# Taking out the products of ones by ones between the norms of a six-stage transformer kernel

## The chip, the cores and the metric

The kernel runs on one core of one Trainium2 chip. The metric is the device time of one execution in microseconds (us). A core has five engines with a program each: PE multiplies matrices (PEld is its loading of the stationary operand), DVE, ACT and POOL work on vectors, SP issues transfers.
## The reference

The input is 256 tokens of 1024 features. Four blocks follow each other, each with a norm ahead of it, and the first two mixers and both MLPs have a second norm behind them. Every norm divides by the root of the mean square over the features:

```python
def rms_norm(x, g):
    xf = x.astype(jnp.float32)
    y = xf * lax.rsqrt(jnp.mean(xf * xf, axis=-1, keepdims=True) + EPS)
    return (y * g.astype(jnp.float32)).astype(x.dtype)

for layer in range(DEPTH):              # mixer A + MLP, then mixer C + MLP
    h = rms_norm(x, norm_mix_pre[layer])
    ...
    x = x + rms_norm(m, norm_mix_post[layer])
    h = rms_norm(x, norm_mlp_pre[layer])
    x = x + rms_norm(sq_relu_mlp(h, mlp_w1[layer], mlp_w2[layer]), norm_mlp_post[layer])
...
for layer in range(DEPTH):              # layer AB, then layer CD, 16 more tokens
    hn = rms_norm_2(h, norm_g[layer])
    out = layer_ab(hn, ...) or layer_cd(hn, ...)
    h = h + out
return rms_norm_2(h[:, PAD_FRONT + N_META:], final_g)
```

The mixers are attentions of several kinds between projections. Nothing in the reference corresponds to the products that the change is about.

## The kernel before

Features lie on the 128 partitions (8 tiles of 128), tokens along the row, 256 of them or 272. A weight matrix comes in tiles of 128 by 128. A transfer brings 16 tiles; ACT rounds 8 of them at a time ("half") into `weights_high` (line 664), DVE subtracts to get `weights_low` (line 1066), and four halves have room. The activations are split in the same way into `operand_high` (ACT, line 710) and `operand_low` (DVE line 1118 for even tiles, POOL line 2331 for odd ones). So each weight tile takes three products on PE, all recorded under line 1775: high by high, low by high, high by low.

Every engine's program is written out in one order, stage by stage: mixer A, MLP 0, mixer C, MLP 1, mixer AB, mixer CD, final norm. At a norm, PE has little to do. ACT squares the residual, DVE adds pairs of squared tiles (line 1108), and PE multiplies a matrix of ones by the four sums of pairs (`pre_stats`, `psum<-squares,ones`), which adds over the partitions. ACT and DVE make the root out of that (ACT lines 695 and 697, DVE lines 1098 to 1104), DVE scales the residual (line 1121), ACT and DVE split it, and the first product of the next stage waits for `operand_low` of tile 0. That first projection (`products_together`) takes the feature tile as its outer loop, so that it can begin as soon as one tile is split. Behind mixer A, mixer C and the MLPs there is also the norm of the branch (`post_stats`), which goes ahead of `pre_stats` in the same way.

`keep_clock(b, n)` gives PE n products of the 128 by 128 matrix of ones by itself, into a bank that nothing reads then. In the profile they are `psum<-ones` of line 1803, two records for each product, since one in this type takes two passes. They wait for no semaphore but the one that the ones are set. In mixer A, where the kernel starts, ACT's order is: round two halves, root, split the activations (`round_h`), then the next halves (`weights.upto(SPLITS // 2)` ahead of the root, `weights.upto(SPLITS)` behind `round_h`).

Of the kernel before, what the change touches and what calls it, by code (L numbers as in the profile page):

```python
# [14 lines left out]
P = 128  # L15
# [447 lines left out]
class Tiles:  # L463
# [123 lines left out]
    def bank(self, b, n=1):  # L587
        return self.psum[:, 512 * b:512 * (b + n)]
# [39 lines left out]
PRE_BANK = {"a": 6, "mlp0": 2, "c": 6, "mlp1": 2, "ab": 6, "cd": 6, "final": 6}  # L628
PRE = {name: n for n, name in enumerate(PRE_BANK)}
POST_BANK = {"a": 4, "mlp0": 0, "c": 4, "mlp1": 0}  # L630
# [1138 lines left out]
def tensor_program(nc, t, sig):  # L1769
    pe, s, plan = nc.tensor, sig.s, sig.plan  # L1770
    bank = t.bank
    w = WeightReader(nc, t, s, plan)

    def matmul(out, lhs, rhs, start, stop):
        return pe.matmul(out, lhs, rhs, start=start, stop=stop, skip_group_check=True)  # L1775
# [7 lines left out]
    def operand(ks, toks):  # L1783
        return [(t.h_high[:, k, toks], t.h_low[:, k, toks]) for k in ks]

    def wait_free(*group):
        before = sig.banks.before[group]
        if before is not None:
            pe.wait_ge(*sig.emptied(*before))

    def wait_emptied(name, n):
        for i in range(n):
            pe.wait_ge(*sig.emptied(name, i))

    def wait_h(norm, k):
        if k % 2:
            pe.wait_ge(s.h_low_pool, 4 * PRE[norm] + (k + 1) // 2)
        else:
            pe.wait_ge(s.h_low_dve, 4 * PRE[norm] + k // 2 + 1)

    def keep_clock(b, n):
        for _ in range(n):
            pe.matmul(bank(b)[:, 0:P], t.ones[:, :], t.ones[:, :], start=True, stop=True)  # L1803

    def product(out, xs, group=(), before=None):
        for k, x in enumerate(xs):
            weight = w.take()
            if before is not None:
                before(k)
            ins = multiply(out, weight, x, k == 0, k == len(xs) - 1)  # L1810
            w.finished(ins, *(group if k == len(xs) - 1 else ()))

    def project(name, n_tiles, xs, width, before=None):

        per = 512 // width
        for g in range((n_tiles + per - 1) // per):
            wait_free(name, g)
            b = bank(sig.banks.bank[name, g])
            n = min(per, n_tiles - g * per)
            for m in range(n):  # L1820
                product(b[:, m * width:(m + 1) * width], xs, (name, g) if m == n - 1 else (), before)

    def products_together(name, outs, xs, ready):
        for k, x in enumerate(xs):
            ready(k)
            for n, (out, first) in enumerate(outs):
                ins = multiply(out, w.take(), x, k == 0 and first, k == len(xs) - 1)
                w.finished(ins, *(name if (k, n) == (len(xs) - 1, len(outs) - 1) else ()))

    def project_tokens(name, xs, firsts, n_cols):  # L1830

        for i in range(len(firsts)):
            wait_free(name, i)
        per = (n_cols + P - 1) // P
        for k, (xh, xl) in enumerate(xs):
            wh, wl = w.take(per)
            for i, first in enumerate(firsts):
                toks = slice(first, first + P)
                ins = multiply(bank(sig.banks.bank[name, i])[:, 0:n_cols], (xh[:, toks], xl[:, toks]),
                               (wh[:, 0:n_cols], wl[:, 0:n_cols]), k == 0, k == len(xs) - 1)  # L1840
            w.finished(ins, *((name,) if k == len(xs) - 1 else ()))

    def pre_stats(norm, k, toks):
        pe.wait_ge(s.pre_paired, 4 * PRE[norm] + k // 2 + 1)
        ins = matmul(bank(PRE_BANK[norm])[:, 0:toks.stop - toks.start], t.ones[:, :], t.sq[:, k, toks], k == 0, k == KD - 2)
        if k == KD - 2:
            ins.then_inc(s.pre_summed, 1)
# [5 lines left out]
            ins.then_inc(s.post_summed, 1)  # L1853

    def after_branch(norm, following, toks):
        keep_clock(POST_BANK[norm] + 1, 10)
        for k in range(0, KD, 2):
            pre_stats(following, k, toks)
        keep_clock(PRE_BANK[following] + 1, 10)

    def out_project(norm, n, banks):
        for pair in range(KD // 2):
            for m in range(2):
                product(bank(banks[pair])[:, m * SEQ:(m + 1) * SEQ], operand(range(KD), X1), ("out", n, pair) if m else ())
            if pair:
                post_stats(norm, pair - 1)
        post_stats(norm, KD // 2 - 1)
# [74 lines left out]
    def mixer_a():  # L1942
        for k in range(0, KD, 2):
            pre_stats("a", k, X1)
        keep_clock(7, 10)
        hk = operand(range(KD), X1)
        products_together(("a_cq",), [(bank(m // 2)[:, (m % 2) * SEQ:(m % 2 + 1) * SEQ], m % 2 == 0) for m in range(6)],
                          hk, lambda k: wait_h("a", k))
        project("a_ckv", 2, hk, SEQ)
        project("a_kr", 1, hk, SEQ)  # L1950
        project("a_gc", 4, hk, SEQ)

        def inner_stats(i, n_t):
            pe.wait_ge(s.inner_squared, i + 1)
            for k in range(n_t):
                ins = matmul(bank(6)[:, 0:SEQ], t.ones[:, :], t.sq[:, k, 0:SEQ], k == 0, k == n_t - 1)
            ins.then_inc(s.inner_summed, 1)
        inner_stats(0, 6)
        project("a_u", 4, hk, SEQ)
        pe.wait_ge(s.inner_scaled, 1)  # L1960
        inner_stats(1, 2)
        project("a_gb", 4, hk, SEQ)
        wait_free("a_swap", 0)
        pe.wait_ge(s.constants_loaded, 16)
        pe.wait_ge(*sig.emptied("a_kr", 0))
        pe.wait_ge(s.a_zeroed, 1)
        pe.matmul(bank(sig.banks.bank["a_swap", 0])[:, 0:SEQ], t.const("rope_swap")[0:MLA_QD, :], t.a_kr[0:MLA_QD, :],
                  start=True, stop=True).then_inc(s.rot_turned, 1)
        inner = [(t.a_c_high[:, k, :], t.a_c_low[:, k, :]) for k in range(KD)]
        pe.wait_ge(s.inner_low, 6)  # L1970
        project("a_q", 8, inner[0:6], SEQ)
        wait_emptied("a_q", 4)
        for pair in range(4):
            wait_free("a_rope", pair)
            pe.matmul(bank(sig.banks.bank["a_rope", pair]), t.const("rope_swap")[0:MLA_QD, :],
                      t.a_qT[0:MLA_QD, 2 * pair:2 * pair + 2, :].rearrange("p h t -> p (h t)"),
                      start=True, stop=True).then_inc(s.rot_turned, 1)
        pe.wait_ge(s.inner_low, 8)
        project("a_k", 4, inner[6:8], SEQ)
        project_tokens("a_v", inner[6:8], (0, P), 512)  # L1980

        pe.wait_ge(s.a_q_roped, 4)
        pe.wait_ge(s.identity_loaded, 16)
        pe.wait_ge(s.a_k_spread_act, 1)
        pe.wait_ge(s.a_k_spread_dve, 1)
        wait_emptied("a_k", 2)
        wait_emptied("a_v", 2)

        def out_of(u):
            if u % 2 == 0 and u >= 4:  # L1990
                pe.wait_ge(s.y_low, 4 + (u - 4) // 2 + 1)
            half = slice(64 * (u % 2), 64 * (u % 2) + 64)
            return bank(4 + u // 2 % 2)[half, 0:SEQ], True, True
        causal_units(0, A_UNITS, lambda u: t.a_qT[0:MLA_QD, u, :], lambda u: t.a_kT[0:MLA_QD, u, :],
                     lambda u: (t.a_val[:, 0, 64 * u:64 * u + 64], t.a_val[:, 1, 64 * u:64 * u + 64]), out_of)
        pe.wait_ge(s.y_low, 8)
        out_project("a", 0, (6, 7, 0, 1))
        after_branch("a", "mlp0", X1)

    def mixer_c():  # L2000
# [113 lines left out]
    def mixer_ab():  # L2114
# [23 lines left out]
        for j in range(2):  # L2138
# [3 lines left out]
                      start=True, stop=True).then_inc(s.g_gated, 1)  # L2142
# [75 lines left out]
            if m % 2 and m > 1:  # L2218
                pre_stats("cd", m - 3, T2)
        pre_stats("cd", KD - 2, T2)  # L2220
        keep_clock(7, 10)

    def mixer_cd():
        hk, hq = operand(range(KD), T2), operand(range(KD), X1)
# [87 lines left out]
        pre_stats("final", KD - 2, X1)  # L2312

    pe.wait_ge(s.constants_set, 1)
    keep_clock(7, 15)
    mixer_a()
    mlp(0, X1, "c")
    mixer_c()
    mlp(1, T2, "ab")
    mixer_ab()  # L2320
    mixer_cd()
    keep_clock(7, 10)

def gpsimd_program(nc, t, sig, by_distance_d):
# [58 lines left out]
def build(nc, weights, params_d, const_d, const2_d, x_d, out_d, by_distance_d, places, places2, plan):  # L2384
    with ExitStack() as ctx:
        sig = Signals(nc, ctx, plan, evacuation_plan())
        t = Tiles(nc, ctx, const_d.shape[1], const2_d.shape[1], places, places2)
        sync_program(nc, t, sig.s, weights, out_d, weights.shape[0])
        scalar_program(nc, t, sig, x_d, params_d, const_d, const2_d)
        gpsimd_program(nc, t, sig, by_distance_d)  # L2390
        tensor_program(nc, t, sig)
        vector_program(nc, t, sig)
# [33 lines left out]
```

## Time and profile before

| what | value |
|---|---|
| runs of the kernel | 1308.93, 1308.91, 1303.02 us (median 1308.91) |
| time of the profiled execution | 1302.3 us |
| its span, first to last instruction | 1301.0 us |
| mean granted clock over the span | 0.928 |
| PE busy | 1191.5 us, 92% |
| DVE, ACT, POOL busy | 745.4, 543.6, 63.1 us |
| products of ones by ones | 125 (250 records) |

The profiled execution took 1302.3 us, 1.3 us more than its span. It is 6.6 us below the median of the three runs and next to the lowest of them. Busy time is the time in which an engine had an instruction under way; the records of PE overlap, so the distance between the starts of two products says more than the duration of one.

### The profile page before, as it was taken

What the parts mean: (1) busy time and instruction counts of PE and PEld (TensorE: products, weight loads), DVE (VectorE), ACT (ScalarE), POOL (GpSimd) and SP (SyncE); (2) the same over time, 40 slices, a digit from 0 to 9 for tenths busy, and PEclk for the clock granted to TensorE, in tenths of its full rate; (3) what the DMA queues carried; (4) which work ended last, traced back from release to release, by engine and by line L of the source; (5) the groups of instructions that cost most, each with busy time, mean ns of one, the idle gap of its engine ahead of it and who ended that gap; (6) DMA issues with size and microseconds to landing.
All of it is one profiled execution on the core that took longest, in us unless ns stands there. A gap on an engine that the chain in (4) does not pass through costs nothing.

```text
span 1301.0 us, 19727 instructions
## 1 busy us (share of the span) xinstructions
PE 1191.5 (92%) x8234; PEld 1064.5 (82%) x8234; DVE 745.4 (57%) x1325; ACT 543.6 (42%) x946; POOL 63.1 (5%) x75
## 2 busy tenths in 40 slices
PE   8998879999979997897999997998997989899996
PEld 7896669999979995576999997886996688798456
DVE  5487577554567447757755456553467556174324
ACT  4344435444433335643544443342344333045531
POOL 1000010000012000001000001200000100000200
PEclk8998989999989888998999998897799999599899
DMA  7433124545532440022455553221342033043000
GB/s 288 177 129 130 35 96 162 194 170 191 191 129 90 139 160 1 1 99 98 144 183 193 195 181 144 90 95 44 118 155 105 1 129 130 1 152 140 1 1 33
DMA packets 23033, 153.38 MB, mean 118 GB/s; under 512 B 2360, under 2 KB 4552, under 8 KB 5152
## 3 DMA queue, kind: packets, MB, share of 16 engines
q1 hardware_dynamic: 20912, 145.76, 31.4%
q10 hardware_dynamic: 1632, 4.64, 1.0%
q0 software_dynamic: 400, 1.72, 0.4%
q8 instruction: 65, 1.06, 0.3%
q14 instruction: 24, 0.20, 0.0%
HBM read 151.04 MB, written 1.07 MB: 117 GB/s over the span
## 4 chain that ended last, share of the span: by engine, by line
PE 79%; DVE 11%; ACT 6%; issue 2%; DMA 1%; ACTq 0%; POOL 0%; DVEq 0%
PE psum L1775 70%; PE psum L2103 2%; PE psum L2105 2%; ACT weights_high L664 1%; ACT c_prob L762 1%; PE psum L2011 1%; DVE branch_out L1140 1%; DVE squares L1108 1%; DVE weights_low L1066 1%; DVE c_stat L1201 1%; DVE squares L1121 1%; DVE c_raw L1195 1%; DMA params<-params_dram 1%; ACT c_turned L770 1%; PE psum L2177 1%
## 5 line engine op out<-in xcount | busy, mean ns | idle before, releaser
L1066 DVE TENSOR_TENSOR weights_low<-weight_ring,weights_high 128x1024 fp32r<-128x1024 f32 x275 | 335.7, 1224 | 362.5 <-ACT weights_high L664 361.8
L664 ACT CAST weights_high<-weight_ring 128x1024 fp32r<-128x1024 f32 x275 | 287.5, 1048 | 408.8 <-PE psum L1775 397.2
L1775 PE MATMUL psum<-operand_high,weights_high 128*128 128x256 f32 (+1 forms) x1432 | 416.2, 291 | 12.4 <-DVE operand_low L1118 4.7
L1775 PE MATMUL psum<-operand_high,weights_low 128*128 128x256 f32 (+1 forms) x1432 | 410.1, 286 | 0.0
L1775 PE MATMUL psum<-operand_low,weights_high 128*128 128x256 f32 (+1 forms) x1432 | 410.1, 286 | 0.0
L1775 PEld LDWEIGHTS psum<-operand_high,weights_high 128*128 128x128 f32 x1432 | 276.6, 193 | 17.5 <-DVE operand_low L1228 5.7
L1775 PEld LDWEIGHTS psum<-operand_low,weights_high 128*128 128x128 f32 x1432 | 275.5, 192 | 0.8
L1775 PEld LDWEIGHTS psum<-operand_high,weights_low 128*128 128x128 f32 x1432 | 276.2, 193 | 0.0
L1775 PE MATMUL psum<-hidden_high,weights_high 128*128 128x256 f32 x512 | 143.9, 281 | 0.0
L1775 PE MATMUL psum<-hidden_high,weights_low 128*128 128x256 f32 x512 | 143.1, 279 | 0.0
L1775 PE MATMUL psum<-hidden_low,weights_high 128*128 128x256 f32 x512 | 143.1, 279 | 0.0
L1775 PEld LDWEIGHTS psum<-hidden_high,weights_high 128*128 128x128 f32 x512 | 96.3, 188 | 0.1
L1775 PEld LDWEIGHTS psum<-hidden_low,weights_high 128*128 128x128 f32 x512 | 96.2, 188 | 0.1
L1775 PEld LDWEIGHTS psum<-hidden_high,weights_low 128*128 128x128 f32 x512 | 96.2, 188 | 0.0
L1775 PE MATMUL psum<-squares,ones 128*128 128x256 f32 (+1 forms) x120 | 48.3, 516 | 40.7 <-DVE squares L1108 26.4
L1775 PEld LDWEIGHTS psum<-squares,ones 128*128 128x128 f32 x120 | 24.5, 240 | 52.9 <-DVE squares L1108 34.9
L1775 PE MATMUL psum<-weights_high,operand_high 128*128 128x512 f32 (+2 forms) x144 | 53.8, 374 | 0.0
L1775 PE MATMUL psum<-weights_low,operand_high 128*128 128x512 f32 (+2 forms) x144 | 53.4, 371 | 0.0
L1775 PE MATMUL psum<-weights_high,operand_low 128*128 128x512 f32 (+2 forms) x144 | 53.3, 370 | 0.0
L2337 POOL TENSOR_TENSOR residual<-residual,branch_out 128x256 f32<-128x256 f32 x16 | 15.4, 961 | 734.8 <-DVE branch_out L1140 734.8
L1803 PEld LDWEIGHTS psum<-ones 128*128 128x128 f32 x250 | 45.6, 278 | 2.6 <-POOL zero_one L2347 1.0
L1803 PE MATMUL psum<-ones 128*128 128x128 f32 x250 | 45.0, 360 | 1.0 <-POOL zero_one L2347 1.0
(357 smaller groups left out, 1490.1 us busy)
## 6 DMA issues: line engine op xcount, KB each, us to landing
weight_ring<-weights_dram SPq DMA_DIRECT2D x138, 1024.0 KB, 4.8
constants<-constants_dram ACTq DMA_DIRECT2D x1, 2084.0 KB, 8.5
d_bias<-by_distance_dram POOLq DMA_DIRECT2D x1, 1664.0 KB, 8.0
residual<-x_t_dram ACTq DMA_DIRECT2D x2, 512.0 KB, 7.5
out_t<-squares SPq DMA_DIRECT2D x1, 1024.0 KB, 4.6
constants<-constants_dram ACTq DMA_DIRECT2D x1, 1009.0 KB, 9.8
params<-params_dram ACTq DMA_DIRECT2D x1, 347.0 KB, 8.3
identity<-constants_dram ACTq DMA_DIRECT2D x1, 64.0 KB, 7.9
```

The lines of the kernel that those rows point to most:

```text
L664: nc.scalar.copy(t.w_high[:, n % SPLITS, :], raw).then_inc(s.weights_rounded, 1)
L762: ins = act.activation(prob[:, i % PROBS, c0:c1], raw[:, i % RAWS, c0:c1], ACT.Exp, bias=stat[:, i % PROBS, n:n + 1], accum_out=stat[:, i ...
L770: act.copy(turned[:, u % TURNED, :], bank(2 + u % 2)[:, 0:3 * P]).then_inc(s.unit_copied, 1)
L1066: nc.vector.tensor_tensor(t.w_low[:, n % SPLITS, :], raw, t.w_high[:, n % SPLITS, :].bitcast(F32), ALU.subtract).then_inc(s.weights_split, 1)
L1108: dve.tensor_tensor(t.sq[:, k, toks], t.sq[:, k, toks], t.sq[:, k + 1, toks], ALU.add).then_inc(s.pre_paired, 1)
L1121: dve.scalar_tensor_tensor(t.sq[:, k, toks], t.xT[:, k, toks], gain[:, k:k + 1], rstd, ALU.mult, ALU.mult).then_inc(s.h_scaled, 1)
L1140: dve.tensor_tensor(t.mT[:, k:k + 2, X1], t.mT[:, k:k + 2, X1], rstd[:, None, :].to_broadcast([P, 2, SEQ]), ALU.mult).then_inc(s.post_scal ...
L1775: return pe.matmul(out, lhs, rhs, start=start, stop=stop, skip_group_check=True)
L1803: pe.matmul(bank(b)[:, 0:P], t.ones[:, :], t.ones[:, :], start=True, stop=True)
L2103: ins = pe.matmul(b[:, cols], vals[0:n, c, DV * h:DV * h + DV], att[0:n, c, h, 0:n], start=True, stop=c == 0)
L2105: ins = pe.matmul(b[:, cols], states[:, c, h // 2], inter[:, h, cols], start=False, stop=True)
L2337: pool.tensor_tensor(t.xT[:, k, X1], t.xT[:, k, X1], t.mT[:, k, X1], ALU.add).then_inc(s.x_pool, 1)
```

## The change

All 125 products of ones by ones are taken out: 15 at the very start, 10 between the sums and the products of mixer A, 10 ahead of and 10 behind the four sums of the norm in each of four `after_branch` calls (mixer A to MLP 0, MLP 0 to mixer C, mixer C to MLP 1, MLP 1 to mixer AB), 10 between mixers AB and CD, 10 at the end beside the final norm.

```diff
-    def keep_clock(b, n):
-        for _ in range(n):
-            pe.matmul(bank(b)[:, 0:P], t.ones[:, :], t.ones[:, :], start=True, stop=True)
-
...
     def after_branch(norm, following, toks):
-        keep_clock(POST_BANK[norm] + 1, 10)
         for k in range(0, KD, 2):
             pre_stats(following, k, toks)
-        keep_clock(PRE_BANK[following] + 1, 10)
...
     def mixer_a():
         for k in range(0, KD, 2):
             pre_stats("a", k, X1)
-        keep_clock(7, 10)
...
         pre_stats("cd", KD - 2, T2)
-        keep_clock(7, 10)
...
     pe.wait_ge(s.constants_set, 1)
-    keep_clock(7, 15)
     mixer_a()
...
     mixer_cd()
-    keep_clock(7, 10)
```

PE's order at the start of the program, as a difference (`-` is only in the kernel before); `squares,ones` are the sums of the norm, `operand_high,weights_high` the first product of mixer A:

```order
-L1803 MATMUL psum<-ones 128x128 x15
 L1775 MATMUL psum<-squares,ones 128x256 x4
-L1803 MATMUL psum<-ones 128x128 x10
 L1775 MATMUL psum<-operand_high,weights_high 128x256
 L1775 MATMUL psum<-operand_low,weights_high 128x256
```

The sums now stand first, and the first product stands directly behind them. PE's order between mixer A and MLP 0, the last two sums of the branch's norm being the `x2`, the four of the next norm the `x4`:

```order
 L1775 MATMUL psum<-operand_low,weights_high 128x256
 L1775 MATMUL psum<-operand_high,weights_low 128x256
-L1775 MATMUL psum<-squares,ones 128x256 x2
-L1803 MATMUL psum<-ones 128x128 x10
-L1775 MATMUL psum<-squares,ones 128x256 x4
-L1803 MATMUL psum<-ones 128x128 x10
+L1775 MATMUL psum<-squares,ones 128x256 x6
 L1775 MATMUL psum<-operand_high,weights_high 128x256
 L1775 MATMUL psum<-operand_low,weights_high 128x256
```

The six sums and the first product of MLP 0 stand directly behind each other. The rows of ACT, DVE and SP are the same in both kernels.

## Rows read from the trace of the kernel before

**Rows 1.** The page: busy time, and the chain that ended last by engine.

```profile
PE 1191.5 (92%) x8234; PEld 1064.5 (82%) x8234; DVE 745.4 (57%) x1325; ACT 543.6 (42%) x946; POOL 63.1 (5%) x75
...
PE 79%; DVE 11%; ACT 6%; issue 2%; DMA 1%; ACTq 0%; POOL 0%; DVEq 0%
```

**Rows 2.** Timeline, mixer A to MLP 0: start, duration, instruction, idle before and releaser.

```profile
177.03 4.02 PE L1803 MATMUL psum<-ones 128*128 128x128 f32 x20
...
187.53 2.07 PE L1775 MATMUL psum<-squares,ones 128*128 128x256 f32 x4 [0.70 <-DVE squares L1108]
...
189.40 3.18 PE L1803 MATMUL psum<-ones 128*128 128x128 f32 x20
...
193.40 0.42 DVE L1118 TENSOR_TENSOR operand_low<-squares,operand_high 128x256 fp32r<-128x256 f32 x1
...
193.87 0.39 PE L1775 MATMUL psum<-operand_high,weights_high 128*128 128x256 f32 x1 [1.29 <-DVE operand_low L1118]
```

**Rows 3.** PE by stretches: from:to, length, busy, granted clock, DMA share, GB/s.

```profile
184.23:187.53 3.30, 1.42 (x3) 0.50 0.00 0
...
10.77:16.95 6.18, 6.18 (x21) 0.50 1.02 422
...
187.53:191.03 3.50, 3.50 (x12) 0.50 0.02 5
191.05:200.00 8.95, 7.66 (x66) 1.00 0.00 0
390.32:395.83 5.51, 5.51 (x22) 0.50 0.00 0
...
610.50:614.28 3.78, 3.78 (x13) 0.50 0.00 0
...
812.48:815.67 3.19, 3.19 (x10) 0.50 0.00 0
...
1064.93:1068.26 3.33, 3.33 (x13) 0.50 0.00 0
...
1034.06:1037.54 3.48, 3.48 (x15) 0.51 0.02 5
1037.56:1041.00 3.44, 3.44 (x29) 1.00 0.00 0
```

**Rows 4.** Timeline of PE around a rise of the clock in mixer A.

```profile
80.41 0.41 PE L1775 MATMUL psum<-operand_high,weights_high 128*128 128x256 f32 x1
...
81.48 0.41 PE L1775 MATMUL psum<-operand_high,weights_low 128*128 128x256 f32 x1
...
82.11 0.28 PE L1775 MATMUL psum<-operand_high,weights_high 128*128 128x256 f32 x1
...
83.89 0.28 PE L1775 MATMUL psum<-operand_high,weights_high 128*128 128x256 f32 x1
```

**Rows 5.** PE's waits: for what, us in total, times, longest.

```profile
PE psum L1775 <- DVE operand_low L1118: 4.7, 5, 1.3
...
PE psum L1775 <- issue: 1.7, 1, 1.7
```

**Rows 6.** Timeline, MLP 0 to mixer C.

```profile
392.19 4.14 PE L1803 MATMUL psum<-ones 128*128 128x128 f32 x20
...
396.66 0.38 PE L1775 MATMUL psum<-operand_high,weights_high 128*128 128x256 f32 x1 [0.33 <-DVE operand_low L1118]
```

**Rows 7.** Timeline, start of mixer A: ACT's rounding of weights and PE's wait.

```profile
23.61 3.89 ACT L664 CAST weights_high<-weight_ring 128x1024 fp32r<-128x1024 f32 x4
...
25.97 0.39 PE L1775 MATMUL psum<-operand_high,weights_high 128*128 128x256 f32 x1 [1.24 <-DVE weights_low L1066]
```

**Rows 8.** The first projection of mixer CD as one stretch, line 1775 on PE alone.

```profile
1070.61:1077.46 6.85, 6.76 (x48) 1.00 0.01 2
```

**Rows 9.** Timeline, the end of the program.

```profile
1290.03 2.40 PE L1803 MATMUL psum<-ones 128*128 128x128 f32 x20
...
1296.31 0.63 SPq L645 DMA_DIRECT2D out_t<-squares  x1
```

## The prediction

> **What bounds the kernel now.** I read the page first. PE is busy for 92% of the span and carries 79% of the chain that ended last [rows 1], so what delays PE's products delays the end, unless the delay falls into a wait that PE has anyway. The reader should then look at one norm in the timeline. PE's last four records of sums start at 187.53. The second run of ones follows them directly, from 189.40 to 192.58, and then PE idles 1.29 us until DVE has written `operand_low` at 193.82 and the first product starts at 193.87 [rows 2]. The products therefore wait for DVE and not for the ones. That holds at all six first projections. The waits view has DVE's `operand_low` as releaser five times, never for longer than 1.3 us, and the sixth is booked as one wait of 1.7 us without a releaser [rows 5]. The shortest of these gaps, 0.33 us, is at mixer C, behind a run of ones that took 4.14 us and ended at 396.33 [rows 6].
>
> The second view is PE by stretches with the granted clock. In the norm behind mixer A the clock is 0.50 from 187.53 to 191.03, while the last sums and the ones run without a gap, and 1.00 from 191.05 on, through the start of the products [rows 3]. The same happens in the other five norms: gapless work that begins at 10.77, 390.32, 610.50, 812.48 and 1064.93 runs at 0.50 for 6.18, 5.51, 3.78, 3.19 and 3.33 us before the clock rises [rows 3]. In all six the work up to the rise holds ones. So in this execution the ones pay for the cold time while PE has nothing else to do, and the products find a warm clock.
>
> **The change part by part.** *The work removed* is worth nothing by itself. The 15 products at the start end before the first sums, which wait for the input, and the clock is cold again when those sums run, from 10.77 on [rows 3]. The run of ones ahead of the four sums (177.03, 4.02 us) ends at 181.05, six microseconds ahead of the last sums, and the clock is back at 0.50 from 184.23 to 187.53 [rows 2, 3]; the last sums, which alone release the root, are cold with it or without. The run at the end starts at 1290.03 and takes 2.40 us, while the output is issued at 1296.31 after a chain of ACT and DVE [rows 9]. The runs ahead of the products end before `operand_low` does [rows 2, 5, 6]. I take 0 for all of these. If the gaps of [rows 5] were shorter than nothing somewhere, removal would gain, but the smallest is 0.33 us with the ones at their longest.
>
> *The clock at the six restarts* is what costs. Without the ones PE idles from the last sum to the first product, 189.60 to 193.87 at MLP 0 [rows 2], and begins the products cold. How long they stay cold is not shown for this place. The nearest row is the projection that starts at 1034.06 behind a sparse stretch: it ran 3.48 us at 0.51 and at 1.00 from 1037.56 on [rows 3]. The shortest and longest gapless stretches before a rise are 3.19 and 6.18 us [rows 3]. Products are gapless work as those were, so these two are my bounds, and I take their middle, 4.7 us, since nothing ties the moment of the restart to that of the rise.
>
> The loss in that time comes from the distance of the starts. Cold, five steps take 81.48 - 80.41 = 1.07 us, 0.214 each; warm, fifteen take 83.89 - 82.11 = 1.78 us, 0.119 each [rows 4]. Work done in a cold microsecond takes 0.119 / 0.214 = 0.555 us warm, so a cold microsecond loses 0.445 us. At 4.7 us this is 2.09 us for each restart, 1.42 at the lower bound, 2.75 at the upper.
>
> The Trainium skill ("TensorE: Matmul & The Clock Gate", section "HAM oscillation — how this bites in real kernels") reckons the penalty as throttled time times one half, since the clock halves. The rows show 0.445, a little less. By the page's half a restart would lose 2.35 us and the sum below would come to 11.7 us instead of 10.2.
>
> *Where the loss meets a wait.* At MLP 0, mixer C, MLP 1 and mixer AB a feature tile feeds 4 weight tiles, 12 products, 1.4 us warm, and PE shows no other wait on `operand_low` than the five first ones [rows 5]. Nothing there absorbs the loss: 4 x 2.09 = 8.4 us. At mixer A, PE waited 1.24 us at 25.97 for weights [rows 7]. ACT rounds that half only behind its own work on the norm, at 23.61, whatever PE does [rows 7]. A later PE finds the weights ready, and the loss shrinks to 2.09 - 1.24 = 0.85 us. At mixer CD a feature tile feeds only 2 weight tiles. The 48 products took 6.85 us [rows 8], where 48 x 0.119 = 5.7 would do, since the split operands came too slowly. Cold, a tile of 6 products takes 1.28 us, so PE falls behind the supply and catches up later, and 1.15 us is absorbed: 0.94 us left.
>
> Sum: 8.4 + 0.85 + 0.94 = 10.2 us. At the bounds it is 4 x 1.42 + 0.18 + 0.27 = 6.1 and 4 x 2.75 + 1.51 + 1.60 = 14.1 us. The profiled execution took 1302.3 us, so an execution like it would take 1312.5. The median of the runs is 6.6 us above that execution, and nothing in the one trace says why. The four known times of the kernel, 1308.93, 1308.91, 1303.02 and 1302.3, have the mean 1305.8, and I put the sum on that: 1316 us. Against the median 1308.91 this is 0.54% slower, against the kernel's own level 0.8%.
>
> **The rivals.** *The ones did not help in the usual execution (not slower).* The rise at 191.04 came when the ones had 1.5 us left to run [rows 2, 3]. Had it been due 2 us later, PE would have been idle, and the products would have started cold with the ones in place. The longest stretch needed before a rise, 6.18 us [rows 3], is more than the last sums and the ones of this norm last together, 189.40 + 3.18 - 187.53 = 5.05 us [rows 2]. If the two runs at 1308.9 are executions in which some restarts were cold already, about three of 2.09 us, then the 6.6 us are part of what the change costs, and the new kernel stands at 1302.3 + 10.2 = 1312.5 in every execution, 0.28% above the median. For it: the runs differ by 5.9 us and the trace is of a fast one. Against it: in the trace six restarts of six are warm. It decides if three restarts or more were cold in the median run.
>
> *The sums alone warm the clock (no change).* If the sums at the end of each norm were enough and the clock stayed up over the idle time, nothing would be lost: 1302 to 1309 us. Against it, the clock is 0.50 through the sums from 184.23 to 187.53 and on to 191.03, and it falls within the norms in spite of them [rows 3].
>
> *The ones hold the products up (faster).* Then each of six restarts would come earlier. At mixer C the ones end at 396.33, `operand_low` is due by 396.66, and a run more than 0.33 us longer than 4.14 us would delay PE [rows 6]. In a bad execution this could save some tenths of a microsecond at each, 2 us in all, and with a clock that stays warm for another reason the time would be about 1301 us. Every gap in [rows 5] speaks against it.
>
> **How the numbers follow.** A measurement of this kernel can tell about 0.5%, 6.5 us, from no change. I give the forecast, six cold restarts on the usual level, 0.52; the rival with cold restarts already in the median run 0.38; sums that suffice 0.05; ones that hold the products up 0.05. The time is that of the forecast, 1316. Its own range is 1305.8 + 6.1 = 1312 to 1305.8 + 14.1 = 1320. The rival with cold restarts already there goes down to 1302.3 + 6.1 = 1308.4, and the upper bound on the level of the median, 1308.9 + 14.1, is 1323. I give 1307 to 1323, which leaves out the two small cases and the outer tails. Slower by over 0.5% has the forecast's 0.52; within 0.5% the 0.38 and the 0.05 of the sums; faster the last 0.05.
>
> **What would show it.** The new trace should have no `psum<-ones` rows, and DVE and ACT should take the same times through each norm, with the last sum cold. The six first products should start at a clock of 0.50, two starts 0.214 us apart, and stay so for 3.2 to 6.2 us. The wait for weights near 26 us in mixer A should be gone or under 0.3 us, and mixer CD's first projection should take 7 to 8.5 us. Each of the four other projections should end 1.4 to 2.8 us later from its first product. If restarts in the new trace are warm, the second rival holds. If they are cold and the time is within 0.5%, the first rival or a gain elsewhere has to be looked for, in the cold stretches of the attention stages. What would make me wrong most easily is the level of the runs, which differ by more than half of the effect.

## The result, and the profile after

Ten runs of each kernel gave a median of 1312.81 us (1311.03 to 1322.88) for the new kernel and 1305.67 us (1298.42 to 1309.74) for the one before. The ratio is 1.007, with a 95% interval of 1.0047 to 1.0093: slower by 0.7%. The medians are 7.1 us apart, the means, 1314.49 and 1305.62, 8.9 us, since two of the new kernel's runs, 1322.30 and 1322.88, lie 8 us above its others. The profiled execution took 1311.03 us.

The page of the new kernel, where the busy time of PE is 33.5 us less than in [rows 1] and the share of the chain is the same:

```profile
span 1309.7 us, 19228 instructions
...
PE 1158.0 (88%) x7984; PEld 1028.9 (79%) x7984; DVE 745.4 (57%) x1325; ACT 544.0 (42%) x946; POOL 63.1 (5%) x75
...
PE 79%; DVE 11%; ACT 6%; issue 2%; DMA 1%; ACTq 0%; DVEq 0%
```

The mean granted clock fell from 0.928 to 0.911. The timeline of the norm ahead of MLP 0, which answers to [rows 2]:

```profile
183.28 1.22 PE L1775 MATMUL psum<-squares,ones 128*128 128x256 f32 x2 [6.48 <-DVE squares L1108]
...
187.13 2.08 PE L1775 MATMUL psum<-squares,ones 128*128 128x256 f32 x4 [0.70 <-DVE squares L1108]
...
189.24 0.47 ACT L695 ACTIVATE branch_out<-psum,zero_one 128x256 f32<-128x256 f32 x1 [1.78 <-PE psum L1775]
...
192.99 0.42 DVE L1118 TENSOR_TENSOR operand_low<-squares,operand_high 128x256 fp32r<-128x256 f32 x1
...
193.47 0.58 PE L1775 MATMUL psum<-operand_high,weights_high 128*128 128x256 f32 x1 [4.26 <-DVE operand_low L1118]
193.84 0.40 ACT L710 CAST operand_high<-squares 128x256 fp32r<-128x256 f32 x1 [0.49 <-DVE squares L1121]
193.84 0.42 PE L1775 MATMUL psum<-operand_low,weights_high 128*128 128x256 f32 x1
194.06 0.41 PE L1775 MATMUL psum<-operand_high,weights_low 128*128 128x256 f32 x1
```

The chain through the norm is unchanged. From the start of the last four records of sums to the first product it takes 193.47 - 187.13 = 6.34 us, as it took 193.87 - 187.53 = 6.34 us in [rows 2]. Only the idle time ahead of the product grew from 1.29 to 4.26 us, and the products start 0.22 us apart instead of 0.12. PE by stretches shows how long that lasts at the six restarts:

```profile
18.98:22.22 3.24, 3.24 (x15) 0.50 0.88 367
...
193.47:196.30 2.83, 2.83 (x13) 0.50 0.00 0
196.32:202.00 5.68, 5.68 (x50) 1.00 0.00 0
397.02:401.10 4.08, 4.08 (x19) 0.50 0.00 0
618.72:622.96 4.24, 4.24 (x20) 0.50 0.00 0
622.98:628.00 5.02, 5.02 (x45) 1.00 0.00 0
822.85:827.76 4.91, 4.91 (x22) 0.50 0.00 0
1077.79:1083.76 5.97, 5.97 (x28) 0.50 0.01 3
```

In the new kernel all six restarts are cold, for 2.8 to 6.0 us, where the kernel before has 1.00 through all six starts, [rows 3] and [rows 8] showing two of them. In PE's waits, the six on the operands are longer by the ones that no longer fill them, 21.5 us where [rows 5] had 4.7, and 4.4 where it had 1.7:

```profile
PE psum L1775 <- DVE operand_low L1118: 21.5, 5, 4.4
...
PE psum L1775 <- issue: 4.4, 1, 4.4
```

What a cold restart cost is read from the start of the first product to a product, or to the first sum of the next norm, at a fixed place behind it, against the kernel before. For MLP 0, before and after:

```profile
193.87:369.19 175.32, 175.32 (x1488) 1.00 0.51 181
```

```profile
193.47:370.05 176.58, 176.58 (x1489) 0.99 0.50 179
```

The 2.84 us of cold clock made the MLP 1.26 us longer. In the same way for all six, in us, from the two traces:

| restart | cold | longer by | stage, first product to first product: before, after |
|---|---|---|---|
| mixer A (145th product) | 3.25 | -0.02 | 175.05, 174.49 |
| MLP 0 (first sum) | 2.84 | 1.26 | 202.79, 203.55 |
| mixer C (289th product) | 4.09 | 1.86 | 220.18, 221.70 |
| MLP 1 (first sum) | 4.25 | 1.86 | 202.27, 204.13 |
| mixer AB (97th product) | 4.93 | 2.19 | 251.50, 254.94 |
| mixer CD (49th product) | 5.98 | 1.56 | 230.39, 231.91 (to the end) |
| sum | 25.34 | 8.71 | |

The spans differ by 1309.7 - 1301.0 = 8.7 us. The rest of each stage moved too, by +1.25 us in mixer AB and by -0.34 to -0.54 in mixer A, MLP 0 and mixer C, and nearly cancels. That it cancels is chance: in the traces of the experiments the rest of one stage differs from the kernel before by up to 7 us.

### The profile page after: what moved, and what is told of

Same layout as the page of the kernel before. It is cut to its first block, busy times and chain, and to the rows that moved or that the text cites. A ratio compares the mean times of both kernels' runs of the same rounds, so it can differ in the third digit from the quotient of the medians.

```text
span 1309.7 us, 19228 instructions
## 1 busy us (share of the span) xinstructions
PE 1158.0 (88%) x7984; PEld 1028.9 (79%) x7984; DVE 745.4 (57%) x1325; ACT 544.0 (42%) x946; POOL 63.1 (5%) x75
## 4 chain that ended last, share of the span: by engine, by line
PE 79%; DVE 11%; ACT 6%; issue 2%; DMA 1%; ACTq 0%; DVEq 0%
PE psum L1775 70%; PE psum L2096 2%; PE psum L2098 1%; ACT weights_high L664 1%; ACT c_prob L762 1%; PE psum L2004 1%; DVE branch_out L1140 1%; DVE squares L1108 1%; DVE weights_low L1066 1%; DVE c_raw L1195 1%; DVE c_stat L1201 1%; DMA params<-params_dram 1%; ACT c_turned L770 1%; PE psum L2170 1%; DVE residual L1143 1%
## 5 line engine op out<-in xcount | busy, mean ns | idle before, releaser
L1775 PE MATMUL psum<-operand_high,weights_high 128*128 128x256 f32 (+1 forms) x1432 | 419.5, 293 | 30.6 <-DVE operand_low L1118 21.5
L1775 PEld LDWEIGHTS psum<-operand_high,weights_high 128*128 128x128 f32 x1432 | 280.5, 196 | 37.7 <-DVE operand_low L1118 24.8
L1775 PEld LDWEIGHTS psum<-operand_low,weights_high 128*128 128x128 f32 x1432 | 279.2, 195 | 0.9
L1775 PEld LDWEIGHTS psum<-operand_high,weights_low 128*128 128x128 f32 x1432 | 279.5, 195 | 0.0
L762 ACT ACTIVATE c_prob<-c_raw,c_stat 128x128 f32<-128x128 f32 x64 | 28.6, 448 | 36.1 <-DVE c_stat L1201 36.0
L700 ACT ACTIVATE squares<-residual 128x512 f32<-128x512 f32 (+1 forms) x28 | 17.6, 637 | 51.0 <-POOL residual L2327 28.7
```

Of the source, the lines that this page charges most:

```text
L700: act.activation(t.sq[:, k:k + 2, toks], t.xT[:, k:k + 2, toks], ACT.Square).then_inc(s.pre_squared, 1)
L762: ins = act.activation(prob[:, i % PROBS, c0:c1], raw[:, i % RAWS, c0:c1], ACT.Exp, bias=stat[:, i % PROBS, n:n + 1], accum_out=stat[:, i ...
```

## The experiments

Each was timed in five rounds against the kernel before on the same chip. The diffs are against the kernel before.

**Ones only directly ahead of the products.**

```diff
     def after_branch(norm, following, toks):
-        keep_clock(POST_BANK[norm] + 1, 10)
...
-    keep_clock(7, 15)
     mixer_a()
...
     mixer_cd()
-    keep_clock(7, 10)
```

> Of the seven places only the runs of ones directly ahead of the products stay: 10 in each of the six norms, 60 of 125. The output is the reference's. My theory (only a run directly ahead of the products is worth anything): the time of the kernel before, ratio 0.997 to 1.003, first products of all or nearly all six projections warm. Rival (the runs at the start, ahead of the sums and at the end share in the gain, since they shorten the cold time before): ratio 1.002 to 1.005, about half of the 0.7% of the change.

Measured: ratio 1.0002 (0.9986 to 1.0019). The starts of the six projections, PE by stretches of this kernel:

```profile
192.30:196.00 3.70, 3.70 (x31) 1.00 0.00 0
394.62:398.00 3.38, 3.38 (x28) 1.00 0.00 0
617.71:621.00 3.29, 3.29 (x28) 1.00 0.00 0
819.94:823.00 3.06, 3.06 (x24) 1.00 0.00 0
1074.57:1078.00 3.43, 3.35 (x23) 1.00 0.00 0
18.81:22.00 3.19, 3.19 (x27) 1.00 0.92 380
```

All six are warm with 60 of the 125 ones. The other 65, at the start, ahead of the sums and at the end, can go without a cost that this measurement shows.

**As many ones, none directly ahead of the products.**

```diff
     def after_branch(norm, following, toks):
-        keep_clock(POST_BANK[norm] + 1, 10)
+        keep_clock(POST_BANK[norm] + 1, 20)
         for k in range(0, KD, 2):
             pre_stats(following, k, toks)
-        keep_clock(PRE_BANK[following] + 1, 10)
...
             pre_stats("a", k, X1)
-        keep_clock(7, 10)
...
-        pre_stats("cd", KD - 2, T2)
         keep_clock(7, 10)
+        pre_stats("cd", KD - 2, T2)
...
-    keep_clock(7, 15)
+    keep_clock(7, 25)
```

> As many ones as in the kernel before, but none between the last sum and the first product: 25 at the start, 20 ahead of the four sums in each of four norms, 10 ahead of the last sum of the norm of mixer CD, 10 at the end. My theory (what counts is what PE does right before the products): the loss of the change stays, ratio 1.004 to 1.010, first products cold for 2.8 to 6.2 us in all six projections. Rival (the amount of work on PE in the norm counts, wherever it lies): ratio 0.998 to 1.003 and warm starts.

Measured: ratio 1.0067 (1.0043 to 1.0091), the loss of the change with none of the ones saved. In MLP 0's norm PE was busy for 8.29 of the 11.15 us up to the end of the sums; in the new kernel it was busy for 3.24 of 11.13 us. The products were cold for 4.35 us all the same:

```profile
176.00:187.15 11.15, 8.29 (x40) 0.81 0.01 2
191.42:195.77 4.35, 4.35 (x20) 0.50 0.00 0
195.79:200.00 4.21, 4.21 (x38) 1.00 0.00 0
```

The six restarts were cold for 3.86, 4.36, 4.95, 3.89, 4.65 and 5.59 us and cost 0.20, 1.93, 2.18, 1.77, 2.07 and 1.37 us, 9.52 together. So it is the place of the ones that counts, not their number.

**Ones at four restarts, or at the two others.** The first kernel takes all ones out but the 10 behind the sums in `after_branch`; the second all but the 10 ahead of the products of mixers A and CD.

```diff
     def after_branch(norm, following, toks):
-        keep_clock(POST_BANK[norm] + 1, 10)
...
             pre_stats("a", k, X1)
-        keep_clock(7, 10)
...
         pre_stats("cd", KD - 2, T2)
-        keep_clock(7, 10)
```

> 10 ones directly ahead of the products only where nothing absorbs a cold restart (MLP 0, mixer C, MLP 1, mixer AB); none at mixers A and CD nor elsewhere. My theory: mixer A's restart is cold but its first projection and what follows ends at most 0.3 us later, since the wait for weights disappears; mixer CD's first 48 products take 7.9 to 8.5 us instead of 6.86. Together 1 to 2 us, ratio 1.000 to 1.003. Rival (each of the six restarts costs the same, 0.7% / 6 each): ratio 1.0023 or more, and both projections 1.4 us longer or more.

```diff
     def after_branch(norm, following, toks):
-        keep_clock(POST_BANK[norm] + 1, 10)
         for k in range(0, KD, 2):
             pre_stats(following, k, toks)
-        keep_clock(PRE_BANK[following] + 1, 10)
```

> The reverse: 10 ones directly ahead of the products of mixers A and CD only. My theory: the four projections restart cold and each is longer by 0.445 of its cold time, 1.3 to 2.8 us, 7 to 8 us together, ratio 1.0045 to 1.008, nearly all of the change. Rival (same cost at each): ratio 1.003 to 1.005.

Measured: 1.0021 (1.0003 to 1.0038) for the first and 1.0079 (1.0049 to 1.0109) for the second. The times alone would leave the rival open at the first, since its limit lies in the interval. The traces decide. In the first, mixer CD's restart was cold for 4.54 us, and its 48 products took 7.79 us where [rows 8] has 6.85:

```profile
1073.83:1078.37 4.54, 4.54 (x21) 0.50 0.00 0
1073.83:1081.62 7.79, 7.79 (x49) 0.71 0.00 0
```

That is 0.93 us for a cold time that costs 2.0 elsewhere. At mixer A, the starts of the products of this kernel were 0.21 us apart until 23.6, as its timeline shows (its record of the clock begins only there):

```profile
18.91 0.58 PE L1775 MATMUL psum<-operand_high,weights_high 128*128 128x256 f32 x1 [4.27 <-DVE operand_low L1118]
...
23.34 0.41 PE L1775 MATMUL psum<-operand_high,weights_low 128*128 128x256 f32 x1
23.56 0.33 PE L1775 MATMUL psum<-operand_high,weights_high 128*128 128x256 f32 x1
23.72 0.28 PE L1775 MATMUL psum<-operand_low,weights_high 128*128 128x256 f32 x1
```

About 4.7 cold us cost 0.56 us at the 145th product, 0.26 more than I expected at the most. In the second kernel the four restarts were cold for 4.49, 5.06, 4.13 and 4.88 us and cost 1.97, 2.28, 1.82 and 2.19 us, 8.26 together.

**Half a run of ones.**

```diff
-        keep_clock(PRE_BANK[following] + 1, 10)
+        keep_clock(PRE_BANK[following] + 1, 5)
```

with the same 5 at mixers A and CD, and none elsewhere.

> Half a run: 5 instead of 10 ones directly ahead of the products of each of the six norms, none elsewhere. If gapless work up to the rise is what counts, 5 ones and the last sums make some 2.7 to 4.1 us, which lies at the lower end of the 3.2 to 6.2 us that preceded a rise: some restarts are cold, some warm, ratio 1.001 to 1.006. If a short stretch of work close to the products were enough, the ratio would be 0.998 to 1.001 with six warm restarts; if the whole run is needed, 1.005 to 1.009 with six cold ones.

Measured: ratio 1.0055 (1.0035 to 1.0074). Five of the six projections had cold stretches of 2.9 to 6.2 us and cost 7.0 us together; mixer C was warm:

```profile
399.16:405.00 5.84, 5.84 (x49) 1.00 0.01 3
617.94:627.00 9.06, 9.06 (x64) 0.81 0.01 2
821.68:827.39 5.71, 5.71 (x25) 0.50 0.01 3
```

At MLP 0 and MLP 1 the clock was up for the first products and fell behind them. Half of the run kept a fifth of the gain (7.0 of 8.7 us lost), and the result lies at the upper end of what I expected of the middle case. The ratio alone would also fit the whole run being needed; the warm mixer C does not.

**14 instead of 10, directly ahead of the products only.**

```diff
-        keep_clock(PRE_BANK[following] + 1, 10)
+        keep_clock(PRE_BANK[following] + 1, 14)
```

with the same 14 at mixers A and CD, and none elsewhere.

> 14 instead of 10 ones directly ahead of the products of each of the six norms, and none elsewhere. In the kernel before 10 take 3.0 to 4.1 us of the 4.3 to 4.7 us between last sum and first product. Theory one (more of the executions of the kernel before have cold restarts, as the 11 us between its fastest and slowest run would allow): the longer run catches the clock more often, ratio 0.994 to 0.999. Theory two (10 are enough; 14 reach past the moment when the operands are ready where the clock is cold for most of the run): ratio 1.000 to 1.004, and waits on the operands shrink to nothing at one or more of the six, with the product 0.3 to 1.2 us late.

Measured: ratio 0.9987 (0.9969 to 1.0005), which tells neither theory from no change. All six restarts were warm, as they were with 10, so there was nothing to catch. The waits on the operands shrank to between 0 and 0.7 us, yet at MLP 0, where no wait is left, `operand_low` was written at 192.44 and the product started at 192.50, as soon behind it as before:

```profile
192.01 0.43 DVE L1118 TENSOR_TENSOR operand_low<-squares,operand_high 128x256 fp32r<-128x256 f32 x1
...
192.50 0.39 PE L1775 MATMUL psum<-operand_high,weights_high 128*128 128x256 f32 x1
```

**Ones nearly everywhere in the norms.**

```diff
     def after_branch(norm, following, toks):
-        keep_clock(POST_BANK[norm] + 1, 10)
+        keep_clock(POST_BANK[norm] + 1, 16)
         for k in range(0, KD, 2):
             pre_stats(following, k, toks)
-        keep_clock(PRE_BANK[following] + 1, 10)
+            if k < KD - 4:
+                keep_clock(PRE_BANK[following] + 1, 2)
+        keep_clock(PRE_BANK[following] + 1, 12)
...
+        keep_clock(7, 10)
         pre_stats("cd", KD - 2, T2)
-        keep_clock(7, 10)
+        keep_clock(7, 12)
```

with 12 at mixer A, 25 at the start and none at the end; the second kernel has 15, 14 (mixer A) and 16 (mixer CD) directly ahead of the products and 13 ahead of the last sum of mixer CD's norm.

> Ones nearly everywhere that PE idles in a norm: 25 at the start, 16 ahead of the four sums, 2 behind the first and 2 behind the second sum, 12 ahead of the products, 10 more ahead of the last sum of the norm of mixer CD, none at the end. My theory (a cold restart costs 0.445 us for each cold us, and cold sums cost too): restarts warm in nearly every execution, the last sum warm, which shortens it by some 0.5 us in most norms: ratio 0.993 to 0.999. Rival (ones in the sums' way delay the sums or the products): ratio 1.001 to 1.004, first products 0.5 to 2 us later behind the first sum than in the kernel before.

> As the filled kernel, with 14 to 16 ones instead of 12 directly ahead of the products and 13 instead of 10 ahead of the last sum of mixer CD's norm, since warm ones take only half the time and left 1.7 us idle there, after which the clock fell within mixer CD's first projection. If that fall is mended and the ones don't reach past the operands, the ratio is 0.994 to 0.998. If they reach past them where the clock was cold, the products start up to 2 us late at such a place and the ratio is 0.998 to 1.002.

Measured: 0.9977 (0.9957 to 0.9997) and 0.9992 (0.9967 to 1.0018). The first is the only kernel whose interval lies below 1, by little. The expected 0.5 us from a warm last sum shows in three of its norms (ahead of MLP 0, mixer C and mixer AB), which took 19.91, 19.91 and 20.21 us from the last product to the next one, where they take 20.4, 20.4 and 20.8 us in the kernel with 14. In no norm did the products start later. At mixer CD its 12 ones were warm and over after 2.84 us, PE idled for 1.73 us, and the clock fell within the projection; the starts go from 0.12 to 0.21 us apart at 1069.6 and back at 1073.0:

```profile
1063.43 2.84 PE L1803 MATMUL psum<-ones 128*128 128x128 f32 x24
1068.00 0.39 PE L1775 MATMUL psum<-operand_high,weights_high 128*128 128x256 f32 x1 [1.73 <-DVE operand_low L1118]
...
1069.62 0.41 PE L1775 MATMUL psum<-operand_low,weights_high 128*128 128x256 f32 x1
...
1073.03 0.28 PE L1775 MATMUL psum<-operand_high,weights_low 128*128 128x256 f32 x1
```

The second kernel mended that (six warm projections) and is not measurably faster. The two intervals overlap, so neither is shown better than the other.

**Ones in the attentions.** All ones of the kernel before stay. The first kernel has the two edits shown; the second has also 9 ahead of mixer A's first scores, 9 behind the scores of unit 1 in mixer C, and in mixer AB 12 ahead of the first scores and 12 behind those of head 2.

```diff
+        pe.wait_ge(*sig.emptied("e_dv", 0))
+        keep_clock(sig.banks.bank["e_dv", 0], 12)
         wait_emptied("e_dq", 2)
...
             if i >= 3:
                 weigh(i - 3)
+            if i in (1, 2):
+                keep_clock(7, 4)
         pe.wait_ge(s.y_low, 22 + 6)
```

> The kernel before with all its ones, and more of them in the attention of mixer CD: 12 in the 3.3 us in which PE waits for the gates ahead of its first scores, and 4 each behind the scores of heads 1 and 2. In the profiles so far this stage took the same, 2.4 us more or 7.2 us more, with 10 or 20 us of it and of what lies ahead cold, whether the norms' restarts were warm or not. If the spread of the runs comes from where the clock rises in such stages, ones here take the slow cases out: ratio 0.995 to 0.999. If PE isn't what limits the stage, or the ones delay the scores, 1.000 to 1.004.

> The same with ones also where PE waits at the attentions of mixer A (9 ahead of the first scores), mixer C (9 behind the scores of unit 1) and mixer AB (12 ahead of the first scores, 12 behind the scores of head 2). If the clock in these stages makes the spread of the runs: ratio 0.990 to 0.997, and the spread between the runs gets smaller. If the ones delay products that other engines wait for, or the clock falls in these stages whatever stands in the gaps, 0.999 to 1.005.

Measured: 1.0038 (1.0021 to 1.0055), slower, and 0.9991 (0.9967 to 1.0016). I expected a gain from the first. Its last attention, by stretches, and below it the same of the kernel before:

```profile
1203.60:1217.70 14.10, 10.62 (x56) 1.00 0.00 0
1217.75:1231.30 13.55, 12.55 (x32) 0.50 0.00 0
1231.40:1263.00 31.60, 31.60 (x150) 1.00 0.00 1
```

```profile
1204.82:1215.00 10.18, 9.08 (x23) 0.50 0.00 0
1215.10:1263.00 47.90, 45.90 (x215) 1.00 0.00 1
```

The ones did warm the first scores. PE then stayed longer in a later wait, 3.35 us where the kernel before has 1.42, and the clock fell during it:

```profile
1218.75 2.58 PE L1775 MATMUL psum<-e_dq,e_dk 128*128 128x256 f32 x6 [3.35 <-ACT s_weights_meta L1028]
```

```profile
1219.72 1.43 PE L1775 MATMUL psum<-e_dq,e_dk 128*128 128x256 f32 x6 [1.42 <-ACT s_weights_meta L1028]
```

In the kernel before the cold time lay in the first scores; here it lies in the products behind them. From the first scores to the end it took 1307.35 - 1202.85 = 104.50 us here and 1300.99 - 1203.66 = 97.33 us in the kernel before. The ones are not needed for this pattern. Three kernels without any in this attention (the ones ahead of the sums, the ones at two restarts, the first filled one) took 104.55 us each, with the clock down over the same stretch, 14.7 to 28.4 us behind the first scores. In the trace of the one with ones at two restarts, whose first scores start at 1209.77, it reads:

```profile
1224.50:1238.10 13.60, 12.18 (x31) 0.50 0.00 1
```

The new kernel and the one with 14 were cold in the first scores, as the kernel before was, and took 97.36 us; the four others were cold in parts of both places and took 99.7 to 99.9. So the traces tie the length of this stage to where in it the clock is cold. That the ones put it into the bad place is not shown by the trace; for it speak only the runs, all twelve of them (1306.73 to 1312.82) above the median of the kernel before beside them, 1305.16.

The second kernel has these ones too and took 103.40 us from the first scores to the end in its trace, yet it is faster than the first: their intervals do not overlap, and the medians are 1304.15 and 1308.94 us. In its trace mixer AB took 246.46 us, where it took 251.35 in the first kernel and 251.50 in the kernel before. So the ones in the three other attentions won back what the first kernel lost. Mixer AB is the likely place, but no run separates the three. The spread of the second kernel's runs, 1299.16 to 1313.05, did not get smaller.

## Why the prediction was right, and where its sizes were off

*The ones cost nothing and buy warm restarts.* Right. Six of six restarts are cold without them. The removed runs at the start, ahead of the sums and at the end were put at 0, and the kernel with only the six runs ahead of the products has the time of the one before.

*The cold microsecond.* Right. I took 0.445 us. At the four restarts that nothing absorbs, 16.11 cold us cost 7.17 us, 0.445 each. In the kernel with ones at the two other restarts only, 18.56 cold us cost 8.26, again 0.445. The Trainium skill ("TensorE: Matmul & The Clock Gate", section "HAM oscillation — how this bites in real kernels") reckons one half of the throttled time. The estimate by that page would be 8.1 and 9.3 us; the measurement is a tenth lower, and it decides.

*The length of a cold restart.* The term that was a little too large. I took 4.7 us between 3.2 and 6.2. The new kernel's trace has 25.34 / 6 = 4.2 us, one of them, 2.84, under my lower bound. The same restart, at MLP 0, was cold for 4.36 and 4.49 us in two other kernels, so one trace does not size it. Over the 16 of this trace, of the kernel with the ones ahead of the sums and of the one with four cold restarts it is (25.34 + 27.30 + 18.56) / 16 = 4.45 us.

*What is absorbed.* Right in kind. At mixer CD 5.98 cold us cost 1.56 us, by my terms 0.445 x 5.98 - 1.15 = 1.51; 5.59 cost 1.37 (1.34 by the terms) and 4.55 cost 0.93 (0.87). At mixer A the waits for weights of [rows 7] are gone in the new kernel, and 3.25 cold us there, 3.86 with the ones ahead of the sums and 6.22 with half a run cost -0.02, 0.20 and 1.24 us, about 0.25 less each than 0.445 times the cold time less 1.24. The wait took up about 1.5 us rather than 1.24. In the kernel before, the products around it start at 24.46, 25.97 and 26.19, which is 1.5 us more than two steps of 0.12; the idle time of 1.24 us that I took from [rows 7] begins only at the modelled end of the product before.

*The sum.* 10.2 us foretold, 8.7 in the restarts of the trace, 7.1 between the medians of the runs and 8.9 between the means. The level that I put the sum on, 1305.8 us, is that of the ten runs of the kernel before, 1305.67. That a level taken from four times came out so close is partly luck, since single runs of the kernel before range over 11 us. Of the 3.2 us by which 1316 is too high, 1.5 are the length of the cold restarts and what was absorbed; the other 1.7 no trace accounts for.

*The rivals.* That the usual execution of the kernel before had cold restarts would have put the new kernel at 1312.5 us, nearer to 1312.81 than my 1316, so the time alone does not decide against it. It would have left the kernel before at 1308.9, where ten runs gave 1305.67, and it fell in so far as traces can show it. Of seven profiles of kernels with at least ten ones directly ahead of each of the six projections, one (the first filled kernel) lost the clock at mixer CD. In the six others (the kernel before, with 10 there alone, with 14, the second filled one, the two with ones in the attentions) 36 restarts of 36 are warm, while their spans lie between 1299.0 and 1307.4 us. No execution of the kernel before other than the profiled one was traced, so it is not excluded for single runs. That the sums alone warm the clock fell with six cold restarts. That the ones hold the products up fell with the kernel of 14.

## What to carry to other kernels

A run of products whose result nobody reads can be worth its place where PE comes back from a wait of some 4 us to a long stretch that it bounds. Only the run directly ahead of that stretch counted here. The gain was 0.445 us for each cold microsecond that it spared, less whatever wait stood in the first microseconds of the stretch. Look for such a wait before counting a restart: at two restarts of six it took up 1.1 to 1.5 us of about 2. Warming PE earlier was no gain at the last attention, where the clock was then cold at a worse place.

## What the runs showed of the hardware that was not expected

How long a restart stayed cold varied from 2.84 to 5.98 us in the kernels without ones directly ahead of it. The Trainium skill ("TensorE: Matmul & The Clock Gate", section "What's actually happening") says that the number of cold products at a start varies between runs of one kernel. No kernel was traced twice here, so these traces do not show that; between restarts of one execution the number varied from 13 to 28.

The place where the clock rises and falls in the attention stages differs between profiles by more than the change is worth, and not because of the norms: with all restarts warm, mixer C (first product to first product of MLP 1) took 220.18 us in the kernel before and 617.71 - 394.62 = 223.09 us in the one with ones only ahead of the products. With the ones ahead of the sums, mixer CD took 1319.9 - 1081.1 = 238.8 us to the end where the kernel before took 230.39. Of the 8.4 us more, 1.37 are its restart and about 7.2 the place of the cold stretch in the last attention, where twelve traces show lengths of 97.3 to 97.4, 99.7 to 99.9 and 103.4 to 104.6 us. What sets the place was not found.
